# A hybrid decoder layer on eight cores: the sample-state transposes and the dt tiles become a generator that the conv jobs call between their blocks, and the barrier ahead of the output projection is moved

## The chip, the cores and the metric

One Trainium2 chip, all 8 cores. Each core runs the same program on its own half of one of four prompt sequences and on 16 of 128 decode samples; nothing is exchanged between cores. The metric is device time of the slowest core, in microseconds (us), as a median of runs.

## What is computed

One layer of a hybrid decoder: an RMSNorm, one input projection whose columns feed a Mamba-2 head group (SSD) and a gated short convolution, and one output projection with residual and final norm. For the samples, state rows from earlier steps are put ahead of the new row.

```python
hn = rmsnorm(u, norm_w)
z_ssd, xbc, dt_raw, z_sc, b_sc, c_sc, h_sc = jnp.split(hn @ w_in, SPLITS, axis=-1)
xbc_full = jnp.concatenate([ssd_buf, xbc], axis=1)           # ssd_buf: 3 earlier rows
xbc_c = silu(causal_dwconv(xbc_full, conv_ssd_w) + conv_ssd_b)
dt = softplus(dt_raw + dt_bias)
y, new_state = ssd_chunked(...)      # prompt;  ssd_recurrent(...) for samples
y_ssd = rmsnorm((y + d_skip * xs) * silu(z_ssd), ssd_norm_w)
v_full = jnp.concatenate([sc_buf, c_sc * h_sc], axis=1)      # sc_buf: 2 earlier rows
y_sc = rmsnorm(b_sc * causal_dwconv(v_full, conv_sc_w) * silu(z_sc), sc_norm_w)
out = u + jnp.concatenate([y_ssd, y_sc], axis=-1) @ w_out    # then a final rmsnorm
```

## The kernel before

A small scheduler (class Sched) takes instructions in the order in which the program adds them, each with an engine and with keys that it reads and writes. It derives the dependences from the keys and gives each engine its own instructions in that order; an engine waits at an instruction until what it depends on has signalled, and what is queued behind it waits too. S.barrier() adds a nop on SyncE that depends on the last instruction of each engine and the last transfer of each DMA semaphore since the barrier before; every later instruction depends on that nop:

```python
for i in self.since_bar:
    o = self.ops[i]
    last[("dma", o.sem) if o.dma else ("eng", o.eng)] = i
```

The stages of a core: norm and transposes of 1024 earlier prompt tokens, their conv jobs and the state that they leave; norm and transposes of the core's own 1072 columns (16 samples, 16 meta or earlier tokens, 1024 tokens), kept as hnT; then the stage of this change; then the chunked scan, the z jobs, the short-conv jobs, the norms and the output projection.

The stage of this change begins behind a barrier. Six rounds each load 16 x 1536 state values (scv) with a SyncE DMA into one of two buffers xin, transpose them on TensorE in 12 pieces of 128 columns (L694) into a PSUM bank, and copy them on ScalarE into sraw (L697), columns 0 to 2 of four per sample; two more rounds do the same with ssc and 16 pieces into svraw (L706, L709). Banks 0 and 2 alternate. Two DRAM-to-DRAM copies follow on SyncE. Then dt_tile is called ten times: 16 matmuls into bank 7 (L442), an add on VectorE (L445), Exp and Ln on ScalarE (L447, L448), and small VectorE steps.

Then run_jobs does 24 conv jobs. Weights of 128 columns each come through POOL's DMA queue into eight slots of Wp (L81 is the helper's line for every DMA), five jobs ahead. A job has three blocks, HS (48 columns), A and B (512 each), of 16 matmuls (L422), each block in the next of seven PSUM banks. epi, behind each block, copies it out on ScalarE (L725, L726, L730); fin, behind the job, is conv4 (Identity L468 on ScalarE, three steps L472 on VectorE, Silu L475 on ScalarE) and the sample conv of the same channel tile from sraw (L738, three steps L741, Silu L744). run_jobs can also call a generator bg: bg[1] steps behind each block's epi and one behind each job's fin. Before, bg is used only later, for the sample states beside the z and short-conv jobs. A barrier and the row outputs (tok_rows) follow.

At the end, behind the last short-conv job, finish_norm (L890, Sqrt L327, reciprocal L328, 16 multiplications L895), two sample_norm (L863 to L873) and small steps on VectorE follow (the last are L981 and L982). The first two 2 MB slabs of W_out are added to POOL's queue behind them in program order (they depend on the matmuls that read the slots last), then comes a barrier, then the transposes L994 of the short-conv outputs, and the loads of x into out_acc, which lies over hnT. The output projection (L1032) goes through eight slabs twice, adding each result into out_acc on VectorE (L1035).

Of the kernel before, what the change touches and what calls it, by code (L numbers as in the profile page):

```python
# [8 lines left out]
AF = mybir.ActivationFunctionType  # L9
# [177 lines left out]
def build(debug=False):  # L187
# [33 lines left out]
    with ExitStack() as es:  # L221
# [87 lines left out]
        def bank(i):  # L309
            return ps[:, 512 * i:512 * (i + 1)]  # L310
# [371 lines left out]

        S.add("dve", lambda e: e.memset(sraw.rearrange("p a b c -> p (a b c)"), 0.0), writes=["sraw", ("hnb", 0), ("hnb", 1)])
        S.add("dve", lambda e: e.memset(svraw[:].rearrange("p a b c -> p (a b c)"), 0.0), writes=["svraw"])
        rnd = 0
        for i in range(3):
            for half in range(2):
                b = rnd % 2
                rnd += 1
                S.dma("sp", xin[b][0:16, 0:1536], scv[:, i, 1536 * half:1536 * (half + 1)], writes=[("xin", b)])  # L690
                pb = 2 * b
                pv = bank(pb)[:, 0:192].rearrange("p (j t) -> p j t", j=12)
                for j in range(12):
# [16 lines left out]
        S.dma("sp", cssd_smp[:, 0:2, :], scv[:, 1:3, :], writes=[("o", "cssd_smp01")])  # L710
        S.dma("sp", csc_smp[:, 0:1, :], ssc[:, 1:2, :], writes=[("o", "csc_smp0")])
        out_keys.extend([("o", "cssd_smp01"), ("o", "csc_smp0")])


        dt_tile(0, 16, dtS[:, 0, :], dtS[:, 1, :], None, "dtS")
        dt_tile(32, 16, dtH[:, 0, :], dtH[:, 1, :], hvec[0:16, 72:73], "dtH")
        for i in range(8):
            dt_tile(OWN0 + 128 * i, 128, dtO[:, i, :], dtaO[:, i, :], None, ("dtO", i), hl=dth_all[:, i, :, :])
        jobs = []
        for ct in range(24):  # L720
            rb = ct % 2

            def epi(c0, c1, pap, pk, rb=rb, ct=ct):
                if c0 == 0:
                    S.add("act", lambda e: e.copy(out=raw[rb][:, 3 + 32:3 + 48], in_=pap[:, 32:48]), reads=[pk], writes=ck("raw", rb, 35, 51))  # L725
                    S.add("act", lambda e: e.copy(out=sraw[:, ct, :, 3], in_=pap[:, 0:16]), reads=[pk], writes=["sraw"])  # L726
                    S.add("dve", lambda e: e.tensor_copy(out=raw[rb][:, 32:35], in_=xlastP[:, ct, :]), reads=[("xlastP", ct)],
                          writes=ck("raw", rb, 32, 35))
                else:
                    S.add("act", lambda e: e.copy(out=raw[rb][:, 3 + c0:3 + c1], in_=pap), reads=[pk], writes=ck("raw", rb, 3 + c0, 3 + c1))  # L730

            def fin(rb=rb, ct=ct):
                S.add("dve", lambda e: e.tensor_copy(out=xlastE[:, ct, :], in_=raw[rb][:, 3 + 1069:3 + 1072]),
                      reads=ck("raw", rb, 1072, 1075), writes=[("xlastE", ct)])
                conv4(rb, ct, 32, NE, post[ct])
                sr = sraw[:, ct, :, :].rearrange("p b c -> p (b c)")
                sa = sacc[:, rb, :]
                S.add("act", lambda e: e.activation(out=sa[:, 3:64], in_=sr[:, 3:64], func=AF.Identity, bias=cb_(ct), scale=cw(3, ct)),  # L738
                      reads=["sraw", "cvec"], writes=[("sacc", rb)])
                for i in range(3):  # L740
                    S.add("dve", lambda e, i=i: e.scalar_tensor_tensor(out=sa[:, 3:64], in0=sr[:, i:i + 61], scalar=cw(i, ct), in1=sa[:, 3:64],  # L741
                                                                       op0=ALU.mult, op1=ALU.add),
                          reads=["sraw", "cvec", ("sacc", rb)], writes=[("sacc", rb)])
                S.add("act", lambda e: e.activation(out=sxp[:, ct, :], in_=sa.rearrange("p (b c) -> p b c", c=4)[:, :, 3], func=AF.Silu),  # L744
                      reads=[("sacc", rb)], writes=[("sxp", ct)])
# [171 lines left out]
        for f in range(16):  # L917
# [65 lines left out]

        wo_pre = {}
        for dc in range(2):
            wk = [("W", 4 * dc + q) for q in range(4)]
            wo_pre[dc] = S.dma("pool", Wout[dc][:], w_out_v[:, :, 256 * dc:256 * (dc + 1)], writes=wk)
        S.barrier()
        stg2 = Sb[:].bitcast(F32)
        for (src_fn, R, dst, okey) in ((lambda f: vlast[:, f, :], 2, csc_fin, "csc_fin"), (lambda f: svraw[:, f, :, 2], 16, csc_smp[:, 1, :], "csc_smp")):  # L990
            for h0 in (0, 8):
                for j in range(8):
                    bi = 6 + j // 4
                    S.add("pe", lambda e, j=j, bi=bi, h0=h0, src_fn=src_fn, R=R: e.transpose(out=bank(bi)[0:R, 128 * (j % 4):128 * (j % 4 + 1)],  # L994
                                                                                             in_=src_fn(h0 + j), identity=identf),
                          reads=["cm", okey + "_src"], writes=[KPS(bi)])
                for q in range(2):
                    S.add("act", lambda e, q=q, R=R: e.copy(out=stg2[0:R, 512 * q:512 * (q + 1)], in_=bank(6 + q)[0:R, :]), reads=[KPS(6 + q)], writes=["stg2"])
# [9 lines left out]
        for hp in range(2):  # L1008
            tiles = ([("s", 16, xsm, y_smp, None)] if hp == 0 else []) + \
                    [("o", 128, xs[1040 + 128 * i:1040 + 128 * (i + 1), :], y_own[128 * i:128 * (i + 1), :], i) for i in range(4 * hp, 4 * hp + 4)]  # L1010
            for ti, (kind, R, usrc, ydst, i) in enumerate(tiles):
                S.dma("sp", out_acc[0:R, ti, :], usrc, writes=[("oacc", ti)])
            for dc in range(8):
# [22 lines left out]
            for ti, (kind, R, usrc, ydst, i) in enumerate(tiles):  # L1036
# [102 lines left out]
```

How the kernel before makes its waits and increments, by code:

```python
        def run(engname, eng):  # L133
            seen = {}
            for op in per_eng[engname]:
                need = {}
                for di in op.deps:
                    d = ops[di]
                    k = semkey(d)
                    if d.ticket > need.get(k, 0):
                        need[k] = d.ticket
                for k, t in need.items():
                    if seen.get(k, 0) >= t:
                        continue
                    seen[k] = t
                    eng.wait_ge(getsem(k), t)
                ins = op.emit(eng)
                if op.dma:
                    ins.then_inc(sems["dma%d" % op.sem], 16)
                elif op.signal:
                    ins.then_inc(sems[op.eng], 1)
            if engname == "sp":
                need = {}
                for di in fin:
                    d = ops[di]
                    k = semkey(d)
                    need[k] = max(need.get(k, 0), d.ticket)
                for k, t in need.items():
                    eng.wait_ge(getsem(k), t)
```

## Time and profile before

| | us |
|---|---|
| median of 2 runs | 2056.99 (2055.4 to 2058.59) |
| the profiled execution | 2060.92 |
| its span on the slowest core (core 0) | 2059.4 |
| spans of the 8 cores | 2040.2 to 2059.4 |
| TensorE busy | 1504.9 (73%) |
| VectorE busy | 891.4 (43%) |
| ScalarE busy | 629.1 (31%) |
| mean granted clock of TensorE, core 0 | 0.863 |

All rows below are of core 0 in the profiled execution; times count from the start of its span. PE is TensorE, PEld its weight loads, DVE VectorE, ACT ScalarE, POOL GpSimd, SPq SyncE's queue.

### The profile page before, as it was taken

What the parts mean: (1) busy time and instruction counts of PE and PEld (TensorE: products, weight loads), DVE (VectorE), ACT (ScalarE), POOL (GpSimd) and SP (SyncE); (2) the same over time, 40 slices, a digit from 0 to 9 for tenths busy, and PEclk for the clock granted to TensorE, in tenths of its full rate; (3) what the DMA queues carried; (4) which work ended last, traced back from release to release, by engine and by line L of the source; (5) the groups of instructions that cost most, each with busy time, mean ns of one, the idle gap of its engine ahead of it and who ended that gap; (6) DMA issues with size and microseconds to landing.
All of it is one profiled execution on the core that took longest, in us unless ns stands there. A gap on an engine that the chain in (4) does not pass through costs nothing.

```text
span 2059.4 us, 30251 instructions; the slowest of 8 cores (2040.2 to 2059.4 us)
## 1 busy us (share of the span) xinstructions
PE 1504.9 (73%) x11010; PEld 909.5 (44%) x11010; DVE 891.4 (43%) x1967; ACT 629.1 (31%) x1305; POOL 202.5 (10%) x154
## 2 busy tenths in 40 slices
PE   1599326387877377774788599999999938897684
PEld 1344125243333265663333244444444416786574
DVE  3445553235444377771444845555552161012002
ACT  3344351134444355551344233333331110002001
POOL 2010000101000011112011011111111000000000
PEclk9999755579899567766999899999999968998897
DMA  9574040765530000007977589999997266899894
GB/s 208 79 72 41 3 166 1 75 66 55 48 31 1 5 2 2 1 2 114 126 131 108 88 129 148 159 148 152 145 112 84 22 79 137 102 119 167 166 130 113
DMA packets 375736, 182.08 MB, mean 88 GB/s; under 512 B 259946, under 2 KB 360554, under 8 KB 371108
## 3 DMA queue, kind: packets, MB, share of 16 engines
q0 software_dynamic: 323792, 98.71, 47.9%
q1 hardware_dynamic: 51796, 81.44, 12.7%
q8 instruction: 89, 1.46, 0.3%
q14 instruction: 59, 0.48, 0.1%
HBM read 252.03 MB, written 27.32 MB: 136 GB/s over the span
## 4 chain that ended last, share of the span: by engine, by line
PE 51%; DVE 18%; DMA 12%; ACT 11%; issue 6%; DVEq 0%; ACTq 0%; SPq 0%; POOLq 0%
PE ps L422 33%; PE ps L1032 8%; DMA s_Wp<-w_out 7%; DVE s_big L472 5%; DMA s_gi<-xs 2%; ACT s_gi L562 2%; DVE s_gi L366 2%; ACT s_big L468 2%; PE ps L555 1%; ACT s_sqb L883 1%; ACT s_post L475 1%; DVE s_gi L895 1%; DVE s_post L837 1%; DVE s_gi L961 1%; DVE s_sacc L741 1%
## 5 line engine op out<-in xcount | busy, mean ns | idle before, releaser
L422 PE MATMUL ps<-s_big,s_Wp 128*128 128x512 bf16 (+1 forms) x5632 | 934.5, 326 | 64.9 <-ACT s_gi L726 45.4
L422 PEld LDWEIGHTS ps<-s_big,s_Wp 128*128 128x128 bf16 x5632 | 440.8, 98 | 552.9 <-issue 96.8
L81 POOL DMA_DIRECT2D s_Wp<-w_in x124 | 141.6, 1147 | 1127.9 <-PE ps L422 860.7
L472 DVE SCALAR_TENSOR_TENSOR s_big<-s_big,s_cvec 128x1040 f32<-128x1040 f32 (+1 forms) x132 | 170.8, 1294 | 60.3 <-ACT s_big L468 51.1
L837 DVE SCALAR_TENSOR_TENSOR s_post<-s_Sf,s_xdts,s_post 128x128 f32<-128x128 f32 x256 | 89.9, 351 | 196.2 <-ACT s_post L835 151.7
L835 ACT ACTIVATE s_post<-s_post,s_decx 128x128 f32<-128x128 f32 x256 | 101.4, 397 | 200.4 <-DVE s_junk L841 185.2
L1032 PE MATMUL ps<-s_Wp,s_post 128*128 128x256 bf16 x1024 | 129.0, 282 | 40.4 <-DMA s_Wp<-w_out 34.9
L1035 DVE TENSOR_TENSOR s_big<-s_big,ps 128x256 f32<-128x256 f32 (+1 forms) x72 | 29.8, 419 | 268.3 <-PE ps L1032 247.2
L1032 PEld LDWEIGHTS ps<-s_Wp,s_post 128*128 128x128 bf16 x1024 | 101.9, 101 | 58.1 <-issue 43.9
L375 PE MATMUL ps<-s_identb,s_gi 128*128 128x128 bf16 (+1 forms) x272 | 30.6, 303 | 130.1 <-DVE s_ss L369 83.1
L1032 PE MATMUL ps<-s_Wp,s_gi 128*128 128x256 bf16 x1024 | 124.3, 275 | 0.0
L1040 ACT ACTIVATE s_post<-s_big 128x2048 f32<-128x2048 f32 (+1 forms) x9 | 17.2, 1909 | 309.5 <-DVE s_ss L1039 309.5
L1032 PEld LDWEIGHTS ps<-s_Wp,s_gi 128*128 128x128 bf16 x1024 | 101.4, 99 | 13.1
L475 ACT ACTIVATE s_post<-s_big 128x1040 bf16<-128x1040 f32 (+1 forms) x44 | 46.8, 1064 | 180.0 <-DVE s_big L472 175.8
L562 ACT ACTIVATE s_gi<-ps,s_negacs 128x128 bf16<-128x128 f32 x256 | 89.2, 366 | 28.5 <-PE ps L558 9.3
L841 DVE SCALAR_TENSOR_TENSOR s_junk<-s_post,s_Sf 128x128 f32<-128x128 f32 x256 | 75.0, 293 | 29.3 <-DVE s_post L837 0.9
L375 PEld LDWEIGHTS ps<-s_identb,s_gi 128*128 128x128 bf16 (+1 forms) x272 | 26.7, 141 | 134.0 <-issue 134.0
L884 PE MATMUL ps<-s_sqb,s_onesb 128*128 128x512 bf16 x64 | 25.0, 391 | 77.4 <-ACT s_sqb L883 71.4
L555 PE MATMUL ps<-s_triLb,s_dth_all 128*128 128x128 bf16 x512 | 66.4, 263 | 19.6 <-ACT s_gi L562 19.6
L81 POOL DMA_DIRECT2D s_Wp<-w_out x16 | 26.8, 1676 | 373.1 <-PE ps L1032 293.5
L558 PE MATMUL ps<-s_penb,s_identb 128*128 128x128 bf16 x256 | 62.4, 264 | 0.0
L634 POOL TENSOR_TENSOR s_Sf<-s_Sf,s_sm 128x2048 f32<-128x2048 f32 x9 | 32.6, 3617 | 298.4 <-ACT s_sm L524 126.8
(204 smaller groups left out, 1530.8 us busy)
## 6 DMA issues: line engine op xcount, KB each, us to landing
s_Wp<-w_in POOLq DMA_DIRECT2D x124, 512.0 KB, 7.5
s_Wp<-w_out POOLq DMA_DIRECT2D x16, 2048.0 KB, 18.9
s_gi<-xs SPq DMA_DIRECT2D x16, 1024.0 KB, 7.7
ssm_smp<-s_post SPq DMA_DIRECT2D x16, 1024.0 KB, 6.7
s_Sf<-scr SPq DMA_DIRECT2D x16, 512.0 KB, 10.5
s_big<-xs SPq DMA_DIRECT2D x8, 1024.0 KB, 13.9
y_own<-s_big SPq DMA_DIRECT2D x8, 1024.0 KB, 3.9
s_gi<-normw_bc SPq DMA_DIRECT2D x1, 1024.0 KB, 9.1
```

Source lines behind the costliest of these rows:

```text
L81: return self.add(eng, lambda e: e.dma_start(out=out, in_=in_, **kw), reads, writes, dma=True)
L375: S.add("pe", lambda e, kt=kt: e.transpose(out=ptr[:, kt, 0:R], in_=hnb[b][0:R, kt * 128:(kt + 1) * 128], identity=identb[0:R, 0:R]), read ...
L422: e.matmul(pap, lhsT=Wslot[s][:, kt, :], rhs=hnT[:, kt, c0:c1], start=(kt == 0), stop=(kt == 15)),
L472: S.add("dve", lambda e, i=i: e.scalar_tensor_tensor(out=acc[rb][:, lo:hi], in0=raw[rb][:, i + lo:i + hi], scalar=cw(i, ct), in1=acc[rb][: ...
L475: S.add("act", lambda e: e.activation(out=dst[:, lo:hi], in_=acc[rb][:, lo:hi], func=AF.Silu), reads=ka, writes=ck("post", ct, lo, hi))
L555: S.add("pe", lambda e, h=h, hl=hl, outp=outp: e.matmul(outp, lhsT=dth[:, hl, h:h + 1].to_broadcast([128, 128]), rhs=triLb[:], start=(hl = ...
L558: S.add("pe", lambda e, outp=outp: e.matmul(outp, lhsT=identb[:], rhs=penb[:], start=False, stop=True), reads=["identb", "penb"], writes=[ ...
L562: S.add("act", lambda e, r=r, h=h, ab=ab: e.activation(out=decT[ab][:, r, :], in_=bank(4 + r // 4)[:, 128 * (r % 4):128 * (r % 4 + 1)], fu ...
L835: S.add("act", lambda e, j=j, b=b, k=k: e.activation(out=St[k][:, j, :], in_=St[k][:, j, :], func=AF.Copy, scale=decx[:, j, b:b + 1]), rea ...
L837: S.add("dve", lambda e, j=j, b=b, k=k, g=g: e.scalar_tensor_tensor(out=St[k][:, j, :], in0=Bc[k][:, 128 * g:128 * (g + 1)], scalar=xdts[: ...
L841: S.add("dve", lambda e, j=j, b=b, k=k, g=g: e.scalar_tensor_tensor(out=junk[:], in0=St[k][:, j, :], scalar=1.0, in1=Bc[k][:, 512 + 128 * ...
L1032: S.add("pe", lambda e, kt=kt, lhsT=lhsT, pap=pap, s=s: e.matmul(pap, lhsT=lhsT, rhs=Wout[s][:, kt, :], start=(kt == 0), stop=(kt == 31)), ...
```

## The change

1. The rounds and the dt tiles become a generator p3_side with a yield behind each of the 8 rounds and 10 tiles. It is set as bg with one step behind each block, so that it is called from the first conv job on; a loop behind run_jobs would take up what is left. All rounds use bank 7.
2. sraw has a key for each channel tile and each of its four rows instead of one. The sample conv becomes sconv(ct); job ct calls sconv(ct - 8) behind its conv4 from job 8 on, and the last eight are called behind the jobs.
3. The two W_out loads and the barrier stand ahead of finish_norm instead of behind the norms, and the first five loads into out_acc stand right behind the barrier. A few write keys are added (Sb, Bc, the keys of St).

```diff
+        SRK = lambda ct, i: ("sraw", ct, i)
...
-        rnd = 0
-        for i in range(3):
-            for half in range(2):
+        def p3_side():
+            rnd = 0
+            for i in range(3):
+                for half in range(2):
+                    b = rnd % 2
+                    rnd += 1
+                    S.dma("sp", xin[b][0:16, 0:1536], scv[:, i, 1536 * half:1536 * (half + 1)], writes=[("xin", b)])
+                    pv = bank(7)[:, 0:192].rearrange("p (j t) -> p j t", j=12)
+                    for j in range(12):
+                        S.add("pe", lambda e, j=j, pv=pv, b=b: e.transpose(out=pv[:, j, :], in_=xin[b][0:16, 128 * j:128 * (j + 1)],
+                                                                          identity=identf[0:16, 0:16]),
+                              reads=[("xin", b), "cm"], writes=[KPS(7)])
+                    S.add("act", lambda e, pv=pv, half=half, i=i: e.copy(out=sraw[:, 12 * half:12 * (half + 1), :, i], in_=pv),
+                          reads=[KPS(7)], writes=[SRK(ct, i) for ct in range(12 * half, 12 * half + 12)])
+                    yield 1
+            for i in range(2):
...
-                pb = 2 * b
...
+                S.add("act", lambda e, pv=pv, i=i: e.copy(out=svraw[:, :, :, i], in_=pv), reads=[KPS(7)], writes=["svraw"])
+                yield 1
...
+            dt_tile(0, 16, dtS[:, 0, :], dtS[:, 1, :], None, "dtS")
+            yield 1
+            dt_tile(32, 16, dtH[:, 0, :], dtH[:, 1, :], hvec[0:16, 72:73], "dtH")
+            yield 1
+            for i in range(8):
+                dt_tile(OWN0 + 128 * i, 128, dtO[:, i, :], dtaO[:, i, :], None, ("dtO", i), hl=dth_all[:, i, :, :])
+                yield 1
+
+        def sconv(ct):
+            rb = ct % 2
...
+            srk = [SRK(ct, i) for i in range(4)]
...
-                    S.add("act", lambda e: e.copy(out=sraw[:, ct, :, 3], in_=pap[:, 0:16]), reads=[pk], writes=["sraw"])
+                    S.add("act", lambda e: e.copy(out=sraw[:, ct, :, 3], in_=pap[:, 0:16]), reads=[pk], writes=[SRK(ct, 3)])
...
+                if ct >= 8:
+                    sconv(ct - 8)
             jobs.append((C_XBC + 128 * ct, [BLK_HS, BLK_A, BLK_B], epi, fin))
+        bg[0], bg[1] = p3_side(), 1
         run_jobs(jobs)
+        while bg[0] is not None:
+            if next(bg[0], "done") == "done":
+                bg[0] = None
+        for ct in range(16, 24):
+            sconv(ct)
...
         run_jobs(jobs)
+        wo_pre = {}
+        for dc in range(2):
+            wk = [("W", 4 * dc + q) for q in range(4)]
+            wo_pre[dc] = S.dma("pool", Wout[dc][:], w_out_v[:, :, 256 * dc:256 * (dc + 1)], writes=wk)
+        while bg[0] is not None:
+            if next(bg[0], "done") == "done":
+                bg[0] = None
+        S.barrier()
+        tiles0 = [("s", 16, xsm, y_smp, None)] + \
+                 [("o", 128, xs[1040 + 128 * i:1040 + 128 * (i + 1), :], y_own[128 * i:128 * (i + 1), :], i) for i in range(4)]
+        for ti, (kind, R, usrc, ydst, i) in enumerate(tiles0):
+            S.dma("sp", out_acc[0:R, ti, :], usrc, writes=[("oacc", ti)])
         finish_norm([(ysc[f], ck("ysc", f, OWN0, NE)) for f in range(16)], 184)
...
-        wo_pre = {}
-        for dc in range(2):
-            wk = [("W", 4 * dc + q) for q in range(4)]
-            wo_pre[dc] = S.dma("pool", Wout[dc][:], w_out_v[:, :, 256 * dc:256 * (dc + 1)], writes=wk)
-        S.barrier()
...
-        S.dma("sp", gfbc[:], fnormw_bc, writes=["Sf"])
+        S.dma("sp", gfbc[:], fnormw_bc, writes=["Sf", ("Bc", 0), ("Bc", 1)])
...
             for ti, (kind, R, usrc, ydst, i) in enumerate(tiles):
-                S.dma("sp", out_acc[0:R, ti, :], usrc, writes=[("oacc", ti)])
+                if hp == 1:
+                    S.dma("sp", out_acc[0:R, ti, :], usrc, writes=[("oacc", ti)])
```

## Rows read from the trace of the kernel before

**Rows 1.** The page, chain that ended last: shares of the span by engine.
```profile
PE 51%; DVE 18%; DMA 12%; ACT 11%; issue 6%; DVEq 0%; ACTq 0%; SPq 0%; POOLq 0%
```

**Rows 2.** Timeline 376 to 452: start us, us, engine, line, what [idle before <-releaser].
```profile
383.24 8.00 POOL L81 DMA_DIRECT2D s_Wp<-w_in  x7 [210.18 <-SPq L92]
...
385.59 2.71 PE L694 MATMUL ps<-s_cm,s_gi 16*128 16x16 f32 x24 [5.85 <-DMA s_gi<-scv]
387.22 0.50 ACT L697 COPY s_gi<-ps 128x192 f32<-128x192 f32 x1 [4.82 <-PE ps L694]
...
412.26 3.56 PE L706 MATMUL ps<-s_cm,s_gi 16*128 16x16 f32 x32 [6.66 <-DMA s_gi<-ssc]
...
419.13 0.23 ACT L447 ACTIVATE s_sm<-s_sm 128x32 f32<-128x32 f32 x1 [0.83 <-DVE s_sm L445]
...
419.19 0.59 PE L442 MATMUL ps<-s_wdt,s_big 128*128 128x32 bf16 x16 [0.79 <-DVE s_sm L445]
...
431.36 20.95 PE L422 MATMUL ps<-s_big,s_Wp 128*128 128x48 bf16 x130
```

**Rows 3.** DMA issues from 383 to 384: us from issue to landing.
```profile
s_Wp<-w_in POOLq DMA_DIRECT2D x1, 512.0 KB, 11.2
```

**Rows 4.** Timeline 545 to 600, all engines: one conv job.
```profile
555.31 0.15 ACT L725 COPY s_big<-ps 128x16 f32<-128x16 f32 x1
...
557.23 1.25 ACT L468 ACTIVATE s_big<-s_big,s_cvec 128x1040 f32<-128x1040 f32 x1
...
558.59 4.11 DVE L472 SCALAR_TENSOR_TENSOR s_big<-s_big,s_cvec 128x1040 f32<-128x1040 f32 x3 [1.18 <-ACT s_big L468]
...
562.79 1.07 ACT L475 ACTIVATE s_post<-s_big 128x1040 bf16<-128x1040 f32 x1 [4.31 <-DVE s_big L472]
563.77 0.42 ACT L738 ACTIVATE s_sacc<-s_gi,s_cvec 128x61 f32<-128x61 f32 x1
...
565.58 0.15 ACT L725 COPY s_big<-ps 128x16 f32<-128x16 f32 x1
```

**Rows 5.** Timeline of TensorE, 430 to 692: three bursts of conv jobs.
```profile
493.36 9.15 PE L422 MATMUL ps<-s_big,s_Wp 128*128 128x512 bf16 x48 [3.07 <-ACT s_gi L726]
...
555.70 17.74 PE L422 MATMUL ps<-s_big,s_Wp 128*128 128x512 bf16 x96 [3.15 <-ACT s_gi L726]
576.23 7.47 PE L422 MATMUL ps<-s_big,s_Wp 128*128 128x512 bf16 x48 [2.79 <-ACT s_gi L726]
```

**Rows 6.** Timeline 1664 to 1765, all engines: from the last job to the output projection.
```profile
1666.23 3.35 POOL L81 DMA_DIRECT2D s_Wp<-w_out  x2 [62.87 <-PE ps L884]
...
1666.94 0.69 DVE L890 TENSOR_SCALAR s_big<-ps 128x512 f32<-128x512 f32 x1
...
1678.23 19.22 DVE L895 SCALAR_TENSOR_TENSOR s_gi<-s_gi,s_cvec,s_big 128x1024 bf16<-128x1024 bf16 x16
...
1707.19 0.14 DVE L982 COPY s_junk<-s_svraw 128x1 f32<-128x1 f32 x1
...
1707.97 3.74 PE L994 MATMUL ps<-s_cm,s_vlast 128*2 128x128 f32 x16 [3.04 <-SPq L92]
...
1717.34 4.34 PE L1032 MATMUL ps<-s_Wp,s_ysn 128*16 128x256 bf16 x32
...
1736.59 1.67 POOL L81 DMA_DIRECT2D s_Wp<-w_out  x1 [67.01 <-PE ps L1032]
```

**Rows 7.** Instructions on the tile Wp, 1660 to 1725: the two w_out loads.
```profile
DMA to landing us min/median/max: 23.4/28.5/33.7
```

**Rows 8.** Windows, TensorE alone: stretch, us, PE busy (x), granted clock, DMA share, GB/s.
```profile
556.53:559.95 3.42, 3.42 (x10) 0.50 0.96 93
```

**Rows 9.** Timeline 376 to 452 again: the table load in conv job 0.
```profile
447.04 1.28 ACT L475 ACT_TABLE_LOAD   x1 [4.30 <-DVE s_big L472]
```

**Rows 10.** Timeline of ScalarE, 430 to 692: start of conv job 5, last Silu.
```profile
492.97 0.15 ACT L725 COPY s_big<-ps 128x16 f32<-128x16 f32 x1
...
689.72 0.23 ACT L744 ACTIVATE s_sxp<-s_sacc 128x16 f32<-128x16 f32 x1 [1.25 <-DVE s_sacc L741]
```

More of the change, by code:

```diff
@@ L681, in build @@
         S.barrier()
-        S.add("dve", lambda e: e.memset(sraw.rearrange("p a b c -> p (a b c)"), 0.0), writes=["sraw", ("hnb", 0), ("hnb", 1)])
+        SRK = lambda ct, i: ("sraw", ct, i)
+        S.add("dve", lambda e: e.memset(sraw.rearrange("p a b c -> p (a b c)"), 0.0),
+              writes=[SRK(ct, i) for ct in range(24) for i in range(4)] + [("hnb", 0), ("hnb", 1)])
         S.add("dve", lambda e: e.memset(svraw[:].rearrange("p a b c -> p (a b c)"), 0.0), writes=["svraw"])
-        rnd = 0
@@ L688, in build @@
                 b = rnd % 2
                 rnd += 1
-                S.dma("sp", xin[b][0:16, 0:1536], scv[:, i, 1536 * half:1536 * (half + 1)], writes=[("xin", b)])
-                pb = 2 * b
-                pv = bank(pb)[:, 0:192].rearrange("p (j t) -> p j t", j=12)
-                for j in range(12):
+                S.dma("sp", xin[b][0:16, :], ssc[:, i, :], writes=[("xin", b)])
+                pv = bank(7)[:, 0:256].rearrange("p (j t) -> p j t", j=16)
+                for j in range(16):
@@ L710, in build @@
[L710 to L718, printed above, removed]
+                          reads=[("xin", b), "cm"], writes=[KPS(7)])
@@ new lines, in p3_side @@
+            yield 1
[4 more added lines that the diff above has]
+            rb = ct % 2
+            sr = sraw[:, ct, :, :].rearrange("p b c -> p (b c)")
+            sa = sacc[:, rb, :]
+            srk = [SRK(ct, i) for i in range(4)]
+            S.add("act", lambda e: e.activation(out=sa[:, 3:64], in_=sr[:, 3:64], func=AF.Identity, bias=cb_(ct), scale=cw(3, ct)),
+                  reads=srk + ["cvec"], writes=[("sacc", rb)])
+            for i in range(3):
+                S.add("dve", lambda e, i=i: e.scalar_tensor_tensor(out=sa[:, 3:64], in0=sr[:, i:i + 61], scalar=cw(i, ct), in1=sa[:, 3:64],
+                                                                   op0=ALU.mult, op1=ALU.add),
+                      reads=srk + ["cvec", ("sacc", rb)], writes=[("sacc", rb)])
+            S.add("act", lambda e: e.activation(out=sxp[:, ct, :], in_=sa.rearrange("p (b c) -> p b c", c=4)[:, :, 3], func=AF.Silu),
+                  reads=[("sacc", rb)], writes=[("sxp", ct)])
@@ L767, in build @@
         tok_rows(lambda ct: xlastE[:, ct, :], 24, 3, cssd_fin, "cssd_fin")
-        S.add("dve", lambda e: e.tensor_copy(out=junk[:, 1:2], in_=sraw[:, 0, 0, 0:1]), reads=["sraw"], writes=["cssd_smp_src"])
+        S.add("dve", lambda e: e.tensor_copy(out=junk[:, 1:2], in_=sraw[:, 0, 0, 0:1]), reads=[SRK(ct, 3) for ct in range(24)], writes=["cssd_smp_src"])
         tok_rows(lambda ct: sraw[:, ct, :, 3], 24, 16, cssd_smp[:, 2, :], "cssd_smp")
@@ L997, in build @@
                 for q in range(2):
[L998 removed]
+                    S.add("act", lambda e, q=q, R=R: e.copy(out=stg2[0:R, 512 * q:512 * (q + 1)], in_=bank(6 + q)[0:R, :]), reads=[KPS(6 + q)], writes=["stg2", "Sb"])
                 S.dma("sp", dst[:, 128 * h0:128 * (h0 + 8)], stg2[0:R, 0:1024], reads=["stg2"], writes=[("o", okey, h0)])
```

29 lines of the change are left out of this document (4 added, 25 removed).

## The prediction

> **What bounds the kernel now.** I read the chain of waits first, then the timelines of the three places that the change touches. In the chain's shares TensorE holds 51%, VectorE 18% and ScalarE 11% [rows 1]: no single engine sets the whole time, so each place has its own limit.
>
> The first place is the stretch ahead of the 24 conv jobs. From the weight issue at 383.24 to the first job matmul at 431.36 TensorE does short transposes and dt matmuls one after the other, each waiting for a DMA or for another engine [rows 2]. The first weight was issued at 383.24 and landed 11.2 us later [rows 3], at 394.4, so 37.0 us of this stretch are not needed by the first job.
>
> The second place is the conv jobs. A job repeats every 10.27 us (555.31 to 565.58) [rows 4], while its 48 matmuls take 7.47 us at full clock [rows 5]. The period is a round trip in program order: ScalarE copies, Identity 1.25, three VectorE steps 4.11, Silu 1.07, then the sample conv, which holds ScalarE from 563.77 to 565.58, 1.81 us [rows 4]. TensorE is up to two jobs ahead, since seven banks rotate; it waits for ScalarE, not the reverse.
>
> The third place is the turn to the output projection. The last projection matmuls are over by 1668; VectorE begins the final norm at 1666.94, its 16 multiplications run 19.22 us from 1678.23, and the first output matmul stands at 1717.34, some 50 us of mostly VectorE work [rows 6]. Beside it run the two first W_out slabs, issued one behind the other from 1666.23 [rows 6]; they land after 23.4 and 33.7 us [rows 7], the second (issued 1667.9) at about 1701.6. They are hidden today.
>
> **Part 1, the side work.** Removed from the front: 37.0 us. Added: 18 steps (8 transpose rounds, 10 dt tiles), one behind each block and one behind each job's end, so four a job, all through jobs 0 to 4.
>
> Their own work is small: 12 transposes 1.4 us (24 took 2.71), 16 take 1.8 (32 took 3.56), a bank copy 0.5, a dt tile 0.6 on TensorE and two activations of 0.23 on ScalarE [rows 2]. What costs is bank 7, which all 18 use. A step's PE work may start only when the step before has been read out of bank 7. The step at a job's end is read by an instruction that stands in ScalarE's or VectorE's queue behind that job's whole conv4. TensorE meets the next step right behind the next job's short HS block, and its queue is in order: blocks A and B of that job stand behind the wait. TensorE's lead of two jobs is gone, and its 6.8 us of A and B now stand in line with conv4 instead of beside it.
>
> Reckoned in queue order, with A and B at 3.4 each and HS 0.6 (together the 7.47), and 0.1 for each handover to another engine. Each job has an idle stretch of TensorE of 5 to 10 us ahead of A. After idle stretches of 3 us the granted clock fell to the 1.2 GHz level: the windows view has 0.50 for a stretch in which matmuls ran without a gap [rows 8], and such jobs took 9.15 instead of 7.47, or 17.74 for two instead of 14.94 [rows 5], 1.7 to 2.8 us lost. I put 2.5 us on block A of each of the five jobs, near the upper row since the idle is longer: A 5.9.
> - Job 0: from 394.4, HS 0.6 + transposes 1.4 + A 5.9 + 1.4 + B 3.4 + 1.4 + copy 0.6 + Identity 1.35 + conv steps 4.2 + table load and Silu 2.4 (1.28 [rows 9] and 1.07) + release of bank 7 by copy 0.5 = 22.7+0.5: 417.6.
> - Job 1: 1.4 + 5.9 + 1.4 + 3.4 + 1.8 + 0.6 + 1.35 + 4.2 + 1.1 + 0.5 = 21.65: 439.3.
> - Jobs 2 and 3 (dt tiles; VectorE's add frees bank 7 right behind conv4's steps): 0.6 + 5.9 + 0.6 + 3.4 + 0.6 + 0.9 (add, Exp, Ln) + 1.35 + 4.2 + 0.3 = 17.85 each: 475.0.
> - Job 4: 0.6 + 5.9 + 0.6 + 3.4 + 0.6 + 1.35 + 4.2 + 2.4 = 19.05: 494.0.
>
> Before, job 5 begins on ScalarE at 492.97 [rows 10]. So the 37 us are spent by job 4: +1.0. The small DMAs of the rounds (TensorE waited 6.66 us for one [rows 2]) are issued two rounds ahead; jobs of 18 to 22 us cover them. Without that cover each would add up to those 7 us.
>
> The sample conv is moved, not removed. Jobs 5 to 7 go without it: −3 × 1.81 = −5.4 (jobs 0 to 4 are reckoned without it above). Jobs 8 to 23 carry one each, as before. The last eight run behind the jobs with nothing beside them, each Identity queued behind the Silu of the one before: 8 × 1.81 = +14.5, and the barrier waits for them. Taking one key for all of sraw apart frees nothing: the copy L726, named as TensorE's releaser [rows 5], was late because ScalarE stood in conv4 and the sample conv, and it still does. Sum at that barrier: +1.0 − 5.4 + 14.5 = **+10**; the last Silu stood at 689.72 [rows 10] and now stands at 700. Bounds: with no clock loss −12.5, so −2.4; with all of A and B at the lower clock, 4.4 more in each of five jobs, +32. I stay at +10.
>
> The interleaving changes ScalarE's function table six times in jobs 2 to 4, where before it changed only in job 0; the row for that is 1.28 us [rows 9]. In jobs 2 and 3 the load for Silu and the load back for Exp run while TensorE does the next A, so they cost nothing here.
> The Trainium skill (ScalarE: Activation LUTs, What ACT_TABLE_LOAD costs) gives about 2.66 us for a switch, a drain included, and its section Table sets: the hidden batching unit advises doing all calls of one set before going to another, which speaks against this change. The trace of before shows only the load; by the page's figure the switches would no longer fit under A, and by my estimate the sum would grow by some 5 us.
>
> **Part 2, the turn.** The two W_out loads, the barrier, and the x loads into out_acc are moved ahead of finish_norm. The barrier is a SyncE nop that waits for the last instruction of each engine and for the last transfer of each DMA semaphore since the previous barrier; all that is added later waits for the nop. The two W_out loads are added just before it. Today the barrier stands behind the norms, where the loads have landed; now the whole norm chain (VectorE, ScalarE's Sqrt, the sample norms, the transposes L994) is queued behind both loads. They cannot come sooner: POOL issues them when the last matmuls free the slots, at 1666.23 as before [rows 6].
>
> So VectorE's L890 moves from 1666.94 to landing 1701.6 + 0.6 (from L982's end to L994, what the nop takes today [rows 6]) = 1702.2: +35.3. From there to the first output matmul it is 50.4 us as before, less 0.6 for the barrier that stood ahead of L994 [rows 6]: **+34.7**. The work that covered 35 us of load is now behind it. Bounds: landings of 2 us sooner or later, +33 to +37.
>
> The earlier x loads (16 rows and 4 × 1 MB on SyncE) give nothing back: from 1717.34 on, TensorE goes through two slabs while they land, and the third slab's load, at 1736.59, is released by TensorE's end with slot 0 and not by them [rows 6]. The output projection goes on in the old rhythm. The added write keys (Sb, Bc, St) name buffers whose readers are long done: nothing.
>
> **Sum.** The profiled execution of before took 2060.92 us (span 2059.4), 3.9 above the median of 2056.99. Against it: +10 + 35 = +45, 2106 for a like execution, and 2102 as a median.
>
> **Rivals.**
> 1. *The front overlaps as meant.* If bank 7 never holds TensorE, jobs 0 to 4 keep the old pace from 394.4 on; ScalarE then bears the side work: 8 × 0.5 + 10 × 0.55 + 6 × 1.28 = 17. Part 1 is −37 + 17 = −20 (−37 if that is hidden too), and with part 2 the sum is −2 to +15: 2055 to 2072, not slower. It decides where the side steps lengthen five jobs by less than 37 / 5 = 7.4 us each; I reckon 8 to 12. For it: today TensorE has 2.8 us to spare in each job [rows 5]. Against it: one bank, read in order. 0.15.
> 2. *The early barrier costs little*, since the loads land sooner or the norms don't stand behind it: part 1 alone, 2067 (2055 to 2089). No W_out slab of the two landed in under 23 us [rows 7]. 0.05.
> 3. *The clock stays low through jobs 0 to 4*: +54 to +68, 2111 to 2125. For it: idle stretches longer than any in the conv jobs now. Against it: from 431.36, after a stretch of short work, 130 matmuls took only 20.95 us [rows 2], less than 2 us above their time at full clock. 0.12.
> The forecast, 2088 to 2111, has 0.68.
>
> **Numbers.** 2102 is the likeliest. The range 2066 to 2124 leaves out most of rival 1 and half of rival 2, some 0.15. A measurement of this kernel tells about 2%, 41 us, from no change: slower by that is above 2098. Of the forecast two thirds (0.46) and all of rival 3 (0.12) lie there: 0.58. Faster by 41 us needs nearly the whole preamble back and no price at the barrier: 0.03. The rest, 0.39, is within 2%.
>
> **What would show it.** First job matmul near 394; in jobs 0 to 4 TensorE idle ahead of the step behind HS, released by ScalarE's L697 copies or VectorE's L445; jobs of 17 to 23 us there and 8.5 in jobs 5 to 7; eight sample convs of 1.8 us behind the last job; L890 starting just after the second W_out landing, with VectorE and TensorE idle for 34 us. Wrong would make it: jobs 0 to 4 near 10 us, full clock throughout, a second slab that lands early, or a norm that begins before the landing.

## The result, and the profile after

The changed kernel takes 2094.34 us (median; 2087.77 to 2220.55), the kernel before 2057.51 on the same chips: a ratio of **1.0159, 95% interval 1.0126 to 1.0191**, slower by some 33 us. (This ratio and those below leave out runs in which a die was disturbed, as those at the far end of the range were, which leaves three in e2, e6 and e7 and two in e8.) The profiled execution took 2106.41 us, 45 above that of before, and its slowest core is 7 instead of 0. Rows below are of core 0 unless they name another, since those of before are of core 0. L698 and L710 are now the transposes of the rounds, L701 and L713 their bank copies, L746, L747 and L751 the copies of epi, L731 to L737 the sample conv, L909 and L914 the start and the multiplications of finish_norm, L1059 the output matmul.

**The front.** Timeline of TensorE in the changed kernel, 385 to 500 (start us, us, engine, line, what, idle before and its releaser):

```profile
393.54 0.80 PE L422 MATMUL ps<-s_big,s_Wp 128*128 128x48 bf16 x16 [12.85 <-DMA s_Wp<-w_in]
...
405.75 0.91 PE L698 MATMUL ps<-s_cm,s_gi 16*128 16x16 f32 x12
...
415.57 1.43 PE L698 MATMUL ps<-s_cm,s_gi 16*128 16x16 f32 x12 [5.52 <-ACT s_gi L747]
416.93 5.36 PE L422 MATMUL ps<-s_big,s_Wp 128*128 128x512 bf16 x16
...
423.07 3.63 PE L422 MATMUL ps<-s_big,s_Wp 128*128 128x512 bf16 x16
...
435.37 0.58 PE L442 MATMUL ps<-s_wdt,s_big 128*16 128x32 bf16 x16 [5.21 <-ACT s_gi L747]
...
452.99 0.59 PE L442 MATMUL ps<-s_wdt,s_big 128*128 128x32 bf16 x16 [5.15 <-DVE s_sm L445]
...
470.08 0.59 PE L442 MATMUL ps<-s_wdt,s_big 128*128 128x32 bf16 x16 [5.14 <-DVE s_sm L445]
```

The first job matmul stands at 393.54 instead of 431.36 [rows 2]. Then, behind the HS block of jobs 1 to 4, TensorE stands idle for over 5 us ahead of the side step, and block A behind the gap takes 5.36 us where B takes 3.63. The releaser named at 415.57 is ScalarE's L747; the next rows show what stood in that queue.

Timeline of ScalarE in the changed kernel, 405 to 475:

```profile
412.57 1.28 ACT L475 ACT_TABLE_LOAD   x1 [4.29 <-DVE s_big L472]
413.86 1.07 ACT L475 ACTIVATE s_post<-s_big 128x1040 bf16<-128x1040 f32 x1
414.84 0.48 ACT L701 COPY s_gi<-ps 128x192 f32<-128x192 f32 x1
...
415.16 0.21 ACT L747 COPY s_gi<-ps 128x16 f32<-128x16 f32 x1
...
455.20 1.28 ACT L447 ACT_TABLE_LOAD   x1
456.49 0.23 ACT L447 ACTIVATE s_sm<-s_sm 128x32 f32<-128x32 f32 x1
```

The transposes at job 0's end were done at 409.5. The copy that reads them out of bank 7 (L701 at 414.84) stands behind conv4's wait for VectorE, a table load and Silu, and TensorE starts when it is over. In jobs 3 and 4 it is VectorE's add L445 behind conv4's steps that frees the bank.

At the end of the conv jobs, timeline of ScalarE, 675 to 700, the first and the last of the eight sample convs behind the jobs (the tail):

```profile
679.30 0.42 ACT L731 ACTIVATE s_sacc<-s_gi,s_cvec 128x61 f32<-128x61 f32 x1
...
692.24 0.42 ACT L731 ACTIVATE s_sacc<-s_gi,s_cvec 128x61 f32<-128x61 f32 x1
693.91 0.23 ACT L737 ACTIVATE s_sxp<-s_sacc 128x16 f32<-128x16 f32 x1 [1.25 <-DVE s_sacc L734]
```

The last Silu stands at 693.91, before at 689.72 [rows 10]: 37.8 us won at the first matmul have become 4.2 lost: job 5 still begins 4.2 us sooner than before (488.81 against 492.97), and the stretch from there to the last Silu is 8.3 us longer.

**The turn.** Timeline of all engines in the changed kernel, 1655 to 1760, and below it the landing of the two W_out slabs from the view of the tile Wp (1655 to 1725):

```profile
1665.80 3.35 POOL L81 DMA_DIRECT2D s_Wp<-w_out  x2 [62.60 <-PE ps L903]
...
1667.27 0.38 PE L903 MATMUL ps<-s_sqb,s_onesb 128*128 128x512 bf16 x1 [2.26 <-ACT s_sqb L902]
1696.63 0.69 DVE L909 TENSOR_SCALAR s_big<-ps 128x512 f32<-128x512 f32 x1 [30.23 <-SPq L92]
1696.64 0.35 SPq L81 DMA_DIRECT2D s_big<-xsm  x1
...
1707.98 19.22 DVE L914 SCALAR_TENSOR_TENSOR s_gi<-s_gi,s_cvec,s_big 128x1024 bf16<-128x1024 bf16 x16
...
1746.73 4.39 PE L1059 MATMUL ps<-s_Wp,s_ysn 128*16 128x256 bf16 x32
```

```profile
DMA to landing us min/median/max: 19.7/24.1/28.6
```

The norm starts at 1696.63 instead of 1666.94 [rows 6]. For 30.23 us VectorE waits for the barrier (L92), and no compute engine works between 1667.6 and 1696.6. The second slab was issued at 1667.5 and landed 28.6 later, at 1696.1; the barrier goes 0.5 behind it. From the norm to the first output matmul it is 50.1 us, before 50.4.

**By stages.** Means over the eight cores of the profiled execution of each kernel, us from the start of each span:

| | last L422 | norm starts | first output matmul | last output matmul |
|---|---|---|---|---|
| before | 1662.8 | 1664.9 | 1715.3 | 2022.7 |
| after | 1661.6 | 1693.4 | 1743.5 | 2052.0 |

So the front and the jobs give nothing (−1.2), the norm starts 28.5 later, and that stays to the end (+29.3). What the profiled execution has beyond it is in the output projection of two cores; windows of three cores there (stretch, us, PE busy and matmuls, granted clock, DMA share, GB/s):

```profile
core 0: us, PE busy (x), PEclk, DMA share, GB/s
...
1850.00:1900.00 50.00, 48.65 (x443) 1.00 0.91 114
...
core 5: us, PE busy (x), PEclk, DMA share, GB/s
...
1850.00:1900.00 50.00, 50.00 (x456) 1.00 0.90 121
...
core 7: us, PE busy (x), PEclk, DMA share, GB/s
...
1850.00:1900.00 50.00, 50.00 (x380) 0.81 0.84 100
```

Cores 6 and 7 had a granted clock of 0.81 to 0.83 from 1800 to 1900, with 380 to 387 matmuls in 50 us instead of some 456; their output projection took 323 and 324 us, that of the other six 296 to 308. The change is not needed for that: in timed runs of the kernel before, too, single pairs of cores are longer by as much at a lower mean clock (last section).

### The profile page after: what moved, and what is told of

The parts are those of the page before. It is cut to its first block, busy times and chain, and to the rows that moved or that the text cites. A ratio compares the mean times of both kernels' runs of the same rounds, so it can differ in the third digit from the quotient of the medians.

```text
span 2104.9 us, 30223 instructions; the slowest of 8 cores (2052.7 to 2104.9 us)
## 1 busy us (share of the span) xinstructions
PE 1542.7 (73%) x11010; PEld 924.4 (44%) x11010; DVE 890.7 (42%) x1967; ACT 637.4 (30%) x1311; POOL 202.5 (10%) x154
## 4 chain that ended last, share of the span: by engine, by line
PE 55%; DVE 16%; DMA 11%; ACT 10%; issue 6%; DVEq 0%; ACTq 0%; SPq 0%; POOLq 0%; POOL 0%
PE ps L422 35%; PE ps L1059 11%; DMA s_Wp<-w_out 6%; DVE s_big L472 4%; DMA s_gi<-xs 3%; ACT s_gi L562 2%; PE ps L555 1%; ACT s_big L468 1%; DVE s_gi L366 1%; ACT s_sqb L902 1%; DVE s_sacc L734 1%; DVE s_gi L914 1%; DVE s_gi L668 1%; DVE s_post L914 1%; ACT s_gi L361 1%
## 5 line engine op out<-in xcount | busy, mean ns | idle before, releaser
L422 PE MATMUL ps<-s_big,s_Wp 128*128 128x512 bf16 (+1 forms) x5632 | 948.8, 329 | 55.9 <-ACT s_gi L747 24.7
L422 PEld LDWEIGHTS ps<-s_big,s_Wp 128*128 128x128 bf16 x5632 | 443.6, 99 | 551.3 <-issue 104.6
L1059 PE MATMUL ps<-s_Wp,s_post 128*128 128x256 bf16 x1024 | 138.9, 296 | 32.3 <-DMA s_Wp<-w_out 30.2
L1059 PE MATMUL ps<-s_Wp,s_gi 128*128 128x256 bf16 x1024 | 134.7, 290 | 0.0
L1059 PEld LDWEIGHTS ps<-s_Wp,s_post 128*128 128x128 bf16 x1024 | 106.8, 105 | 54.9 <-issue 35.7
L1059 PEld LDWEIGHTS ps<-s_Wp,s_gi 128*128 128x128 bf16 x1024 | 106.4, 104 | 18.0
```

The lines of the kernel that those rows point to most:

```text
L422: e.matmul(pap, lhsT=Wslot[s][:, kt, :], rhs=hnT[:, kt, c0:c1], start=(kt == 0), stop=(kt == 15)),
L1059: S.add("pe", lambda e, kt=kt, lhsT=lhsT, pap=pap, s=s: e.matmul(pap, lhsT=lhsT, rhs=Wout[s][:, kt, :], start=(kt == 0), stop=(kt == 31)), ...
```

## Experiments

Theory: the end costs its 28 to 30 us because the barrier counts the two loads; the front gives nothing because a single bank ties TensorE to the end of ScalarE's and VectorE's queues. Rivals: the end costs because of the early x loads or the norm's new place; the front is limited by ScalarE's own additional work, by the table loads, or by the clock.

**The two halves apart.** e1_front_only has the new front and the old turn, e2_end_only the reverse.

> The interleaved side work and the delayed sample conv alone; W_out loads, barrier and x loads stand where they stood before. Theory (bank 7 holds TensorE in jobs 0 to 4, and the eight sample convs behind the jobs cost 14.5 us): the 37 us won at the front are spent again, 0 to +4 us, 2057 to 2062. Rival A (the front overlaps as meant, and the turn costs more than the whole change shows): 20 to 37 us faster, 2020 to 2038. If the front alone carries the loss: near 2090.

> The kernel before with the W_out loads, the barrier and the five x loads ahead of the norms, and nothing else. Theory (the norms wait for the second W_out slab, 28 to 34 us after its issue): +28 to +34 us, 2085 to 2091, with VectorE idle from the last job to the landing. Rival A: +50 us or more, since the front would have won 20. Rival C (the price at the turn comes from the cores being apart in time after the new front): about 0 here.

Ratios to the kernel before: 0.9999 (0.9963 to 1.0036) for the front, 1.0137 (1.0093 to 1.0181) for the end. The first output matmul stands at 1716.4 and 1745.7 (means over the cores; before 1715.3). The two add up to the whole within the intervals: all of the loss is in the turn, and the front's gain of 37 us is spent inside the conv jobs and in the tail behind them.

**The barrier ahead of the loads.** e3_barrier_first is the changed kernel with two statements exchanged:

```diff
-        wo_pre = {}
-        for dc in range(2):
-            ...
-            wo_pre[dc] = S.dma("pool", Wout[dc][:], ...)
         while bg[0] is not None:
...
         S.barrier()
+        wo_pre = {}
+        for dc in range(2):
+            ...
+            wo_pre[dc] = S.dma("pool", Wout[dc][:], ...)
```

> The changed kernel with one swap: the barrier stands ahead of the two W_out loads instead of behind them; the x loads stay behind both. Theory (the wait for these two landings is the whole price of the turn): within 2 us of the front alone, 2055 to 2062; the first norm instruction within 1 us of the last job's end. Rival B (the price is the x loads moved ahead of the norms, which now share the DMA engines with W_out): still near 2085 to 2094, and the second slab lands more than 40 us after its issue.

1.0014 (0.9969 to 1.0059): the loss is gone. Timeline of VectorE, timeline of POOL and the DMA issues of that kernel (KB each, median us to landing), 1660 to 1685:

```profile
1668.62 0.69 DVE L909 TENSOR_SCALAR s_big<-ps 128x512 f32<-128x512 f32 x1 [1.93 <-SPq L92]
...
1669.52 3.36 POOL L81 DMA_DIRECT2D s_Wp<-w_out  x2 [66.03 <-SPq L92]
...
s_Wp<-w_out POOLq DMA_DIRECT2D x2, 2048.0 KB, 34.0
```

The barrier still stands ahead of the norm, and VectorE waits 1.93 us for it instead of 30.23 (under 1 was expected). The x loads still go out early; beside them the second slab now lands after 41.1 us (mean over the cores 41.5; 28.1 in the changed kernel, 32.8 before), at some 1712, in each core 4 to 8 us ahead of the first output matmul (1719.1 in the mean). So beyond those 1.9 us neither the x loads nor the norm's place costs anything here, and landings up to 13 us later stay hidden. It was what the barrier counted.

**Four banks for the side steps.** e4_four_banks is e3 with steps that go round banks 4 to 7; the jobs keep banks 0 to 3.

```diff
+            def nb():
+                stp[0] += 1
+                return 4 + stp[0] % 4
...
-                    pv = bank(7)[:, 0:192].rearrange("p (j t) -> p j t", j=12)
+                    sb = nb()
+                    pv = bank(sb)[:, 0:192].rearrange("p (j t) -> p j t", j=12)
...
+        bank_pool[0] = [0, 1, 2, 3]
```

> As the barrier-first kernel, but the side steps take turns over banks 4 to 7 and the conv jobs use banks 0 to 3, so that a step meets a bank that was read a whole job earlier. Theory (waiting for the one bank 7 puts blocks A and B in line with conv4): jobs 0 to 4 shrink from 17 to 22 us to some 13 to 17 (what is left is ScalarE's own side work, its table loads and the small DMAs of the rounds, two of which arrive every 8.7 us), some 17 us faster than barrier-first, 2038 to 2046. Rival D (the jobs are long because ScalarE has the side work and the table loads, or because of the clock): within 5 us of barrier-first.

0.9982 (0.9949 to 1.0015); first output matmul 1710.7, 8.4 ahead of e3's, not 17. Half a miss. Timeline of TensorE in core 3 of that kernel, 385 to 440 (the transposes are L705 and L718):

```profile
410.52 0.89 PE L705 MATMUL ps<-s_cm,s_gi 16*128 16x16 f32 x12 [2.37 <-DMA s_gi<-scv]
...
414.90 1.43 PE L705 MATMUL ps<-s_cm,s_gi 16*128 16x16 f32 x12 [2.99 <-DMA s_gi<-scv]
...
430.08 1.14 PE L718 MATMUL ps<-s_cm,s_gi 16*128 16x16 f32 x16 [1.83 <-DMA s_gi<-ssc]
```

The waits for ScalarE are gone and waits for the small loads stand in their place: a round's load may go out only when the round two before has left its buffer xin. Jobs 2 to 4 became shorter (16.9, 15.5 and 12.4 us between the copies of their HS blocks; in e3, in the same core, 21.8, 17.1 and 14.7), jobs 0 and 1 hardly did (20.7 and 18.9 against 20.4 and 19.9; 20.7 and 18.2 against 20.9 and 20.1 in the mean over the cores).

**The loads ahead as well.** e9_loads_ahead is e4 with all eight state loads issued at once ahead of the jobs, each into its own place:

```diff
+        for r in range(8):
+            src, p0, o, n, dst, ks = rounds[r]
+            S.dma("sp", gi[p0:p0 + 16, o:o + 256 * n].bitcast(F32), src, writes=[("xg", r)])
...
-                    S.dma("sp", xin[b][0:16, 0:1536], scv[:, i, 1536 * half:1536 * (half + 1)], writes=[("xin", b)])
```

> The kernel with four banks for the side steps, and all eight state loads issued at once ahead of the jobs into places of their own, so that no side step waits for a transfer. Two theories of what was left in that kernel's front. First: the transfers were next behind the bank. Then TensorE's waits of 1.8 to 3.0 us for a load are gone, jobs 0 and 1 (20.7 and 18.9 us) become 14 to 17, and the first output matmul stands 5 to 9 us earlier (mean over the cores 1702 to 1706 against 1710.7), ratio to the kernel before 0.992 to 0.996. Rival: ScalarE's own work (copies, table loads, activations of the dt tiles between the conv steps) set those jobs, and the load waits lay beside it: first output matmul 1709 to 1712, ratio 0.997 to 1.000. By either theory it stays above the kernel that overlaps the loads in place (1685.3), since the steps still stretch five jobs.

0.9935 (0.9907 to 0.9964), first output matmul 1701.7, 13.6 ahead of before. Timelines of TensorE and ScalarE in core 0 of that kernel, 385 to 500 (transposes L709):

```profile
405.75 0.57 PE L422 MATMUL ps<-s_big,s_Wp 128*128 128x48 bf16 x16
406.26 0.91 PE L709 MATMUL ps<-s_cm,s_gi 16*128 16x16 f32 x12
407.11 3.63 PE L422 MATMUL ps<-s_big,s_Wp 128*128 128x512 bf16 x16
...
439.66 0.59 PE L442 MATMUL ps<-s_wdt,s_big 128*128 128x32 bf16 x16 [3.95 <-DVE s_sm L445]
```

```profile
433.92 1.28 ACT L475 ACT_TABLE_LOAD   x1 [4.29 <-DVE s_big L472]
...
436.31 1.28 ACT L447 ACT_TABLE_LOAD   x1
...
439.61 0.23 ACT L447 ACTIVATE s_sm<-s_sm 128x32 f32<-128x32 f32 x1 [1.31 <-DVE s_sm L445]
...
441.52 0.23 ACT L447 ACTIVATE s_sm<-s_sm 128x32 f32<-128x32 f32 x1 [0.89 <-DVE s_sm L445]
```

TensorE goes from 391.69 to 435.7 without a gap, through jobs 0 to 3 with their steps between, and block A takes 3.6 us in jobs 1 to 3. Job 1 falls from 18.3 to 10.0 us in core 0, further than expected. Job 0 does not fall (20.6 us in the mean, in e4 20.7), against the expectation: its conv4 begins when its own block B has been copied, and no wait for a load stands ahead of that. (Job 0's first copy stands 4.4 us later in the mean than in e4, 396.7 against 392.3, so the eight loads at once are not free.) What is left is in ScalarE's queue: jobs 2 to 4, with the dt tiles, take 14.5, 15.5 and 12.4 us where jobs 5 to 7 take 8.5. That is 16.9 us, of which the six table loads in them are 7.7 and 20 activations of 0.23 are 4.6. The rest is no work but waits: ahead of Exp ScalarE waits 6.1 us in all for the add L445, which stands in VectorE's queue behind the small steps of the dt tile before (these parts overlap a little, so they add up to more than 16.9). So the bank, then the loads, then ScalarE's work and its waits for VectorE stood behind each other. The first two layers are shown by taking them away; the last is read from these rows, and no run takes the table loads away alone.

**The dt tiles ahead of the jobs.** e5_dt_first is e3 with the ten dt_tile calls taken out of the generator and put ahead of the jobs; only the rounds are interleaved.

> As the barrier-first kernel, but only the eight transpose rounds are interleaved; the ten dt tiles are done at once ahead of the jobs, in the 11 us in which TensorE waits for the first weight anyway. Theory (the side steps of jobs 2 to 4 cost some 8 us a job by holding up the next job behind conv4, where the same tiles in a row took 15.6 us): job 0 starts some 5 us later, jobs 2 to 4 fall from 53 us to some 26, together 20 to 25 us faster than barrier-first, 2036 to 2044. Rival D (side work costs the same wherever it stands): no change from barrier-first.

1.0008 (0.9976 to 1.004), a miss in time. By stages the front did shrink: first output matmul 1705.8, 13.3 ahead of e3. In core 3 jobs 2 to 4 fell from 53.6 to 28.3 us in all, but job 0's first copy stands 11.0 us later in the mean (403.2 against 392.2) instead of the 5 reckoned: ten dt tiles, most of them 1.9 us behind the one before. In the profiled execution, though, cores 6 and 7 had the lower clock in the output projection again (332 and 325 us there). Windows, 1760 to 1810, cores 5 and 6:

```profile
core 5: us, PE busy (x), PEclk, DMA share, GB/s
1760.00:1810.00 50.00, 50.00 (x454) 1.00 0.87 115
...
core 6: us, PE busy (x), PEclk, DMA share, GB/s
1760.00:1810.00 50.00, 49.69 (x376) 0.81 0.83 92
```

The spans and mean clocks of the timed runs show such pairs too: in five of the eight runs behind the ratio (this execution is one of them) one or two pairs are some 10 to 30 us longer than the rest, at a mean granted clock around 0.85, where the rest mostly have 0.86. The three runs without such a pair took 2043.06, 2048.49 and 2051.11 us against 2056.73, the median of before beside them. That fits the earlier first output matmul, but three runs picked afterwards do not settle what this edit is worth in time.

**The side work beside itself, not beside the jobs.** e6_overlap_in_place is the kernel before with its order, but with all eight loads issued at once, rounds and dt tiles alternating over seven banks, and four places for the dt tiles' intermediate instead of one:

```diff
+        for r in range(8):
+            rload(r)
...
+        for t in range(10):
+            tl = ddo(t)
+            if pend is not None:
+                pend()
+            pend = tl
+            if t >= 2:
+                rdo(nr)
+                nr += 1
```

> The kernel before, nothing interleaved with the jobs: all eight state loads are issued at once into separate places, and rounds and dt tiles alternate over seven banks and four places of sm, the VectorE rest of each dt tile behind the next tile's add. Theory (the preamble was long by its waits and not by its work): the first job matmul at 400 to 405 instead of 431, 26 to 31 us faster than before, 2028 to 2034. Rival (the loads and not the single buffers set the preamble): first job matmul beyond 415, under 16 us won.

0.9835 (0.9801 to 0.9869); first output matmul 1685.3, 30.0 ahead of before. Timeline of TensorE in core 0, 383 to 420 (transposes L706):

```profile
396.00 0.60 PE L442 MATMUL ps<-s_wdt,s_big 128*128 128x32 bf16 x16
396.53 1.88 PE L706 MATMUL ps<-s_cm,s_gi 16*128 16x16 f32 x16
...
400.70 19.51 PE L422 MATMUL ps<-s_big,s_Wp 128*128 128x48 bf16 x123
```

The two kinds of step fill each other's waits. The first job starts at 400.70, some 6 us behind the time at which its weights landed in the kernel before [rows 3], and no job is stretched. That is 30 of the 37 us, against 13.6 for the best interleaved version.

**The sample conv inside conv4.** e7_woven is the kernel before with the sample conv's three parts put into the gaps of conv4 of the same job:

```diff
+            if weave:
+                weave[0]()
             for i in range(3):
                 S.add("dve", ...)
+            if weave:
+                weave[1]()
             S.add("act", lambda e: e.activation(out=dst[:, lo:hi], ..., func=AF.Silu), ...)
+            if weave:
+                weave[2]()
```

> The kernel before with the sample conv of each job woven into conv4 of the same job: its Identity right behind conv4's Identity, its three VectorE steps behind conv4's, its Silu behind conv4's Silu. Theory (a conv job's period is the round trip of ScalarE and VectorE, and the sample conv adds 1.81 us to it): period 8.6 to 8.8 us instead of 10.27, 35 to 40 us faster than before, 2018 to 2026. Rival (TensorE sets the period): under 10 us.

0.985 (0.9799 to 0.9901); first output matmul 1674.1 in the profiled execution, 41.2 ahead. Timeline of core 0, 555 to 575:

```profile
559.36 0.42 ACT L745 ACTIVATE s_sacc<-s_gi,s_cvec 128x61 f32<-128x61 f32 x1
559.56 4.11 DVE L474 SCALAR_TENSOR_TENSOR s_big<-s_big,s_cvec 128x1040 f32<-128x1040 f32 x3 [1.18 <-ACT s_big L468]
...
563.76 1.07 ACT L479 ACTIVATE s_post<-s_big 128x1040 bf16<-128x1040 f32 x1 [3.98 <-DVE s_big L474]
...
564.74 0.22 ACT L755 ACTIVATE s_sxp<-s_sacc 128x16 f32<-128x16 f32 x1
564.87 0.15 ACT L731 COPY s_big<-ps 128x16 f32<-128x16 f32 x1
```

The sample conv's Identity now lies under VectorE's 4.11 us, its VectorE steps beside Silu: of the 1.81 us that it held ScalarE [rows 4] some 0.2 stay. This moves no work to another job and so leaves no tail.

**Both.** e8_both is e6 with e7.

> The overlapped preamble and the woven sample conv together, on the kernel before. Theory: the two add up, 61 to 70 us faster than before, 1988 to 2000. Rival (TensorE or the weight loads become the bound of the conv jobs once they start earlier and run faster): under 50 us, and jobs in which ScalarE waits for TensorE.

**0.966 (0.9619 to 0.9701)**, from two runs (1984.62 and 1992.24); first output matmul 1644.6, 70.7 ahead of before: the sum of the two, 30.0 and 41.2. It is the fastest version tried.

## Why the prediction was right

2102 was forecast, 2094 came, by the forecast's mechanisms. By the ratio +33 us came where +45 was forecast; both terms were too large, the front (+10, measured +1.5) and the turn (+34.7, measured 28.2; both in the mean over the cores), so neither error hid the other. That the profiled execution took 2106.41, just the 2106 forecast for one like that of before, is luck: it holds the 20 us that cores 6 and 7 lost. The steps:

- *First job matmul.* 394.4 said, 393.54 measured.
- *The steps' gates behind bank 7.* Said and measured in core 0: 417.6 and 415.57, 439.3 and 435.37, 457.1 and 452.99, 475.0 and 470.08, job 5 on ScalarE 494.0 and 488.81. The mechanism is shown by e4 (bank wait gone) and e9 (TensorE without a gap). The five jobs came out 4.3 us shorter, some 2 of it because 12 and 16 transposes took 0.91 and 1.17 us where the clock was up; 1.4 and 1.8 from a stretch ahead of the jobs had been carried to all. Block A's loss (5.4 to 6.1 measured, 5.9 said) was right. The reason given, that the clock fell after idle stretches of 3 us, is true of some jobs of the kernel before only; timeline of its TensorE, 430 to 692, where others keep the 7.47 us of full clock:

```profile
586.78 7.47 PE L422 MATMUL ps<-s_big,s_Wp 128*128 128x512 bf16 x48 [3.08 <-ACT s_gi L726]
...
638.63 7.47 PE L422 MATMUL ps<-s_big,s_Wp 128*128 128x512 bf16 x48 [3.20 <-ACT s_gi L726]
```

- *Loads of the rounds.* They were put at nothing, as covered by jobs of 18 to 22 us. In the changed kernel TensorE did wait 2.00 us for one in core 0, and e9 shows that beneath the bank they held job 1: without those waits it takes 10.0 us. Job 0 they did not hold.
- *The sample conv's tail.* −5.4 + 14.5 = +9.1 said; from job 5 to the last Silu it is 205.1 us instead of 196.8, +8.3. In all the front was put at +10 and is +4.2 in core 0 and +1.5 in the mean at the last Silu. Of the 6 us between the two in core 0, 5.2 are in the start and jobs 0 to 4 (+1.0 said, −4.2 measured) and 0.8 in the tail. This is the first mis-sized term.
- *Function tables.* 1.28 us per load and hidden under block A: measured 1.28, and with the bank in the way those of jobs 2 and 3 cost nothing visible. In e9, with the bank and the loads out of the way, they are 7.7 us of ScalarE's 16.9. The Trainium skill's figure of 2.66 us with a drain (ScalarE: Activation LUTs, What ACT_TABLE_LOAD costs) is not what these rows show: from the load at 455.20 to the next activation it is 1.29 us. Its advice to do all calls of one set together (same page, Table sets: the hidden batching unit) fits e9's remainder.
- *The barrier.* +34.7 said, 29.7 measured in core 0 at the norm's start, 28.2 in the mean at the first output matmul. e3 shows the mechanism. The size was off because the second slab's 33.7 us [rows 7] was taken from core 0 as fixed: before, it landed after 30.2 to 35.0 us over the cores, mean 32.8, and in the changed kernel after 23.6 to 32.1, mean 28.1. That is the second mis-sized term. Why it landed sooner was not tested; e2, with the same turn, has 30.5, and e1, with the old one, 31.7. The two shortest landings, 23.6 and 23.5 us, are those of core 1 of the changed kernel and core 2 of e2, whose last job ended 10 us or more ahead of every other core's, counted from each core's own start; that loads of several cores hold each other up is a guess that this allows and no run tests.
- *Output projection as before.* 308.5 us from first to last matmul in the mean, before 307.4, cores 6 and 7 included.
- *Rivals.* Rival 1 comes about only in e9, once bank and loads are out of the way, and there near its price: at the start of job 5 e9 is 22.8 us ahead of before in the mean, where 20 was reckoned. Its total had a slip: the tail's +9.1 was left out, which would stand under rival 1 as well, so its 2055 to 2072 should have been 2064 to 2081, mostly inside the stated range. Rival 2 did not happen; e3 shows what it takes. Rival 3 did not either: blocks B took 3.6 us, their time at full clock.

## What to carry to other kernels

Background work between the blocks of a job is free only if nothing that it holds (a bank, a staging buffer, a place in an in-order queue) is released by an instruction behind the job's own longest chain; give it places of its own first, and look whether the pieces of side work can cover each other instead. A barrier that counts all open transfers turns every prefetch issued ahead of it into a wait: put the barrier first, then the prefetch. A duration read in one core or one stretch (a landing, a transpose at the lower clock) is a range when it is carried elsewhere.

## What the runs showed of the hardware

In the dense output projection single pairs of cores had a granted clock of 0.81, between the two levels of 1.2 and 2.4 GHz: cores 6 and 7 of the changed kernel (380 matmuls in 50 us against 456) and of e5, while core 5 of the same die was at 1.00 under the same load. In cores 6 and 7 of the changed kernel it went from 0.96 (1760 to 1800) to 0.83 and 0.81 (1800 to 1900) while TensorE was busy all the time; it costs such a core some 20 us. Neither the change nor these two cores are special: in timed runs of the kernel before each of the four pairs was once the longest, cores 0 and 1 (2070.8 and 2080.8 us at a mean clock of 0.849 and 0.848, the others 2030 to 2052 at 0.859 to 0.873), 2 and 3 (2075.9 and 2069.7), 4 and 5 (2071.0 and 2064.4), 6 and 7 (2075.5 and 2069.1). For those runs only the mean clock is on record, not the stretch in which it was lower. What picks the pair is open. The Trainium skill (TensorE: Matmul & The Clock Gate, Part 1: The HAM clock gate) describes a peak-current limit that takes "the whole die" to 13/16, which is 0.81, once three cores run dense matmuls. The level agrees; in these two executions it held two cores of four, and in those of before, e3, e4, e6 and e9 all eight cores were at 1.00 under this load (1780 to 1820, 342 to 366 matmuls in 40 us).

The second of two 2 MB slabs landed after 28 to 33 us in the mean by itself behind the first, and after 41.5 with 4 MB of x loads beside them (e3).
